# Expert matmuls in an encoder block: high and low products in alternating order, left-over rows turned at full height, the second expert's rows prepared during the first

## The chip, the cores and the metric

The kernel runs on one core of one Trainium2 chip. The metric is device time in microseconds (us) of one execution. Six things work side by side in a core: TensorE (PE in the profile; its weight loads are listed apart as PEld), VectorE (DVE), ScalarE (ACT), GpSimd (POOL), SyncE (SP, which here only issues transfers) and the DMA engines. Each engine runs its own list of instructions in order and waits for semaphores that the others raise.

## The reference, cut to what matters

One encoder block on 1,040 rows (16 meta tokens and 1,024 tokens) of width 1,024, float32. Differential attention and a pooling mixer come first and then an expert-choice mixture. The change is in the mixture:

```python
def _expert_choice_ffn(h, w_router, w_gate, w_up, w_down):
    cap = EXPERT_CAPACITY_FACTOR * L // N_EXPERTS            # 2 * 1040 // 16 = 130 rows
    aff = softmax(h @ w_router)
    gates, idx = lax.top_k(swapaxes(aff, 1, 2), cap)
    xg = h[idx]                                              # 16 experts x 130 rows x 1024
    a = silu(xg @ w_gate) * (xg @ w_up)                      # w_gate, w_up: 16 x 1024 x 2048
    y = (a @ w_down) * gates                                 # w_down: 16 x 2048 x 1024
    return zeros(L, D).at[idx].add(y)
```

Each of the 16 experts takes its own 130 rows, 128 and 2 left over, and three weight matrices of 8 MB each.

## The kernel before, in words

Everything up to the routing takes about 740 us. From there on the 16 experts are computed one after another.

**Precision.** float32 products are built of two parts. A weight tile `raw` is cut by ScalarE into a high part `w_hi` (float32r, `cut_hi`, L887) and by VectorE into a low part `w_lo` (bfloat16, the difference, `cut_lo`, L1235). The rows are cut in the same way: `x_hl` holds high and low side by side (130 + 130 columns), `x_bf` the rows in bfloat16. TensorE multiplies `w_hi` by all 260 columns of `x_hl` (L1587) and `w_lo` by the 130 of `x_bf` (L1590). The last two steps of the sum, high plus low columns, are made by ScalarE (`take_part`, L896, out of PSUM) and VectorE (`add_parts`, L1242).

**Units.** Weights come in 192 chunks of 1,024 x 512 (2 MB), eight of gate and up and four of down for each expert. A chunk is two units of 256 columns, and a unit two tiles of 128 columns. `products` does a unit: for each tile 8 high products and then 8 low ones (one for each 128 of the 1,024 inputs), all into one PSUM bank; the two tiles of a unit lie in two neighbouring banks, and three such pairs of banks (0 to 5) go round. There are 384 units.

**Order of the work.** TensorE does `gate_up(0)`, then `gate_up(1)`, `down(0)`, `gate_up(2)`, `down(1)` and so on: 16 units of gate and up, 8 of down. ScalarE and VectorE cut each unit four units ahead of TensorE (`ahead`), in their own lists and between their other work: four buffers each of `w_hi` and `w_lo`, and four of `raw`. In `gate_up`, POOL multiplies silu by up (`hidden`: `act_f` L639, `a_bf` L640), ScalarE copies the high part of it (`hidden_hi`, L910), and POOL makes the low part (L642). The two lists interlock: ScalarE's `cut_hi` of every fourth unit stands behind a `hidden_hi`, that is behind POOL's `act_f`.

**Rows of an expert.** POOL gathers them by indirect DMA: 128 rows into `xg` and 2 into `xgx`. TensorE turns them (`x_transposes`, three parts b = 0, 1, 2 with 3, 3 and 2 blocks of 128 columns, in PSUM banks 6, 7 and 6): for each block one turn of `xg` (L1560) and one of the two rows of `xgx` (L1561). The third part waits until VectorE has read the first out of bank 6 (`xl_ready`). ScalarE copies high part and bfloat16 (`take_x`, L919, L920), VectorE subtracts for the low part (L1270). For expert e + 2 this is done within `down(e)`, after its units 0 and 3; for expert 1 it is done between `gate_up(0)` and `gate_up(1)`. There is one set of `x_hl` and `x_bf`. Results are turned back (`y_transposes`, L1575) within a later `gate_up`.

## Time and profile before

| | us |
|---|---|
| median of 3 runs | 2034.25 (2032.78 to 2040.07) |
| the profiled execution | 2033.44 |
| its span, first to last instruction | 2031.7 |
| TensorE busy in the span | 1810.5 (89%) |
| VectorE busy | 1552.2 (76%) |
| ScalarE busy | 1313.9 (65%) |
| POOL busy | 840.5 (41%) |
| mean granted clock of TensorE | 0.953 of full speed |

The page of the profile gives busy time by engine and by group of instructions; a view by stages gives the same for stretches of time, with the granted clock (1.00 is 2.4 GHz, 0.50 is 1.2 GHz) and the DMA engines' share; the timeline lists instructions one by one, and puts equal ones in a row together. Matmuls overlap: a recorded matmul lasts longer than the step to the next one, and steps are read from start to start. The span is made of about 740 us before the experts, where TensorE is often idle, and about 1,290 us of experts, the output's last transfer included.

### The profile page before, as it was taken

What the parts mean: (1) busy time and instruction counts of PE and PEld (TensorE: products, weight loads), DVE (VectorE), ACT (ScalarE), POOL (GpSimd) and SP (SyncE); (2) the same over time, 40 slices, a digit from 0 to 9 for tenths busy, and PEclk for the clock granted to TensorE, in tenths of its full rate; (3) what the DMA queues carried; (4) which work ended last, traced back from release to release, by engine and by line L of the source; (5) the groups of instructions that cost most, each with busy time, mean ns of one, the idle gap of its engine ahead of it and who ended that gap; (6) DMA issues with size and microseconds to landing.
All of it is one profiled execution on the core that took longest, in us unless ns stands there. A gap on an engine that the chain in (4) does not pass through costs nothing.

```text
span 2031.7 us, 37674 instructions
## 1 busy us (share of the span) xinstructions
PE 1810.5 (89%) x15654; PEld 1611.5 (79%) x15654; DVE 1552.2 (76%) x1558; ACT 1313.9 (65%) x1736; POOL 840.5 (41%) x578
## 2 busy tenths in 40 slices
PE   4999869999689119899999999999999999999994
PEld 3798747676545009799999999999999999999994
DVE  5139977888763876688888888888888888888882
ACT  5126666777622206677877877877877877878772
POOL 1045640000021024636556556455466465465351
PEclk9999989999889559899999999999999999999997
DMA  5012284241154226799999999999999999999994
GB/s 191 15 49 78 89 177 128 59 90 54 42 176 168 86 93 219 263 344 326 354 331 352 352 326 351 354 324 348 353 327 349 353 325 351 355 324 353 344 321 125
DMA packets 243177, 488.56 MB, mean 240 GB/s; under 512 B 9296, under 2 KB 28368, under 8 KB 242816
## 3 DMA queue, kind: packets, MB, share of 16 engines
q1 hardware_dynamic: 233920, 456.33, 63.3%
q0 software_dynamic: 9088, 29.83, 6.8%
q8 instruction: 124, 2.03, 0.4%
q14 instruction: 45, 0.37, 0.1%
HBM read 456.31 MB, written 34.01 MB: 241 GB/s over the span
## 4 chain that ended last, share of the span: by engine, by line
PE 72%; DVE 12%; ACT 6%; issue 5%; POOL 3%; DMA 2%; SPq 0%; DVEq 0%; ACTq 0%; POOLq 0%
PE PS L1587 34%; PE PS L1590 16%; PE PS L1522 3%; PE PS L1365 3%; PE PS L1350 3%; PE PS L1441 2%; PE PS L1389 2%; DVE tmp_r L1090 2%; PE PS L1421 2%; ACT w_hi L887 2%; PE PS L1404 2%; PE PS L1575 1%; PE PS L1560 1%; POOL act_f L639 1%; DMA w_out_r<-in_w_out 1%
## 5 line engine op out<-in xcount | busy, mean ns | idle before, releaser
L1235 DVE TENSOR_TENSOR w_lo<-raw,w_hi 128x2048 bf16<-128x2048 f32 x384 | 917.6, 2396 | 193.0 <-ACT w_hi L887 192.9
L887 ACT ACTIVATE w_hi<-raw 128x2048 fp32r<-128x2048 f32 x384 | 731.3, 1909 | 40.2 <-PE PS L1590 36.4
L1587 PE MATMUL PS<-x_hl,w_hi 128*128 128x260 f32 x4096 | 618.6, 293 | 4.9 <-DVE gate_s L1242 2.5
L1587 PEld LDWEIGHTS PS<-x_hl,w_hi 128*128 128x128 f32 x4096 | 523.0, 190 | 5.9 <-DVE w_lo L1235 2.9
L639 POOL TENSOR_TENSOR act_f<-silu,up_s 128x260 f32<-128x260 f32 x128 | 194.6, 1521 | 383.7 <-issue 370.4
L1590 PE MATMUL PS<-x_bf,w_lo 128*128 128x130 bf16 x4096 | 329.4, 222 | 0.0
L1587 PE MATMUL PS<-a_hl,w_hi 128*128 128x260 f32 x2048 | 308.5, 293 | 0.0
L1587 PEld LDWEIGHTS PS<-a_hl,w_hi 128*128 128x128 f32 x2048 | 261.2, 189 | 0.7 <-DVE w_lo L1235 0.2
L1590 PEld LDWEIGHTS PS<-x_bf,w_lo 128*128 128x128 bf16 x4096 | 239.3, 98 | 26.4
L642 POOL TENSOR_TENSOR a_hl<-act_f,a_hl 128x260 fp32r<-128x260 f32 x128 | 177.3, 1386 | 116.0 <-ACT a_hl L910 116.0
L896 ACT ACTIVATE low_sum<-PS 128x260 f32<-128x260 f32 x320 | 122.7, 383 | 132.5 <-PE PS L1590 131.9
L640 POOL TENSOR_TENSOR a_bf<-silu,up_s 128x260 bf16<-128x260 f32 x128 | 185.0, 1445 | 0.0
L1590 PE MATMUL PS<-a_bf,w_lo 128*128 128x130 bf16 x2048 | 164.2, 222 | 0.0
L1590 PEld LDWEIGHTS PS<-a_bf,w_lo 128*128 128x128 bf16 x2048 | 119.1, 98 | 12.0
L625 POOL TENSOR_TENSOR out_r<-out_r,hp_r 128x1024 f32<-128x1024 f32 (+1 forms) x9 | 21.5, 2388 | 212.0 <-DMA hp_r<-sums 211.9
L910 ACT ACTIVATE a_hl<-act_f 128x260 fp32r<-128x260 f32 x128 | 53.0, 414 | 84.7 <-POOL act_f L639 84.7
L1365 PE MATMUL PS<-hT_hi,w_in_hi 128*128 128x346 f32 (+1 forms) x288 | 98.8, 343 | 2.9 <-issue 2.9
L768 ACT ACTIVATE aT_hi<-PS 128x384 fp32r<-128x384 f32 (+1 forms) x108 | 49.5, 458 | 70.5 <-PE PS L1404 69.6
L605 POOL DMA_INDIRECT xg<-table,idx x16 | 45.6, 2848 | 117.2 <-DVE gat L1228 93.4
L1389 PE MATMUL PS<-stk 128*128 128x348 f32 (+1 forms) x432 | 85.8, 348 | 9.2 <-DMA stk<-parts 4.8
L1365 PE MATMUL PS<-hT_lo,w_in_hi 128*128 128x346 f32 (+1 forms) x288 | 93.2, 324 | 0.0
L1365 PE MATMUL PS<-hT_hi,w_in_lo 128*128 128x346 f32 (+1 forms) x288 | 93.0, 323 | 0.0
(160 smaller groups left out, 2508.3 us busy)
## 6 DMA issues: line engine op xcount, KB each, us to landing
raw<-in_w_gate SPq DMA_DIRECT2D x64, 2048.0 KB, 11.6
raw<-in_w_up SPq DMA_DIRECT2D x64, 2048.0 KB, 9.8
raw<-in_w_down SPq DMA_DIRECT2D x64, 2048.0 KB, 8.9
stk<-parts POOLq DMA_DIRECT2D x24, 520.0 KB, 9.5
w_raw<-in_w_in SPq DMA_DIRECT2D x12, 512.0 KB, 4.4
parts<-stage SPq DMA_DIRECT2D x16, 346.0 KB, 3.0
w_out_r<-in_w_out SPq DMA_DIRECT2D x2, 2048.0 KB, 19.8
sums<-out_half SPq DMA_DIRECT2D x16, 256.0 KB, 2.0
```

What stands on the lines that cost most here:

```text
L639: pool.tensor_tensor(act_f[u][:], gate[:], up_s[u][:], ALU.mult).then_inc(a_pool, 1)
L640: pool.tensor_tensor(a_bf[e % 2][:, fs, :], gate[:], up_s[u][:], ALU.mult).then_inc(a_pool, 1)
L642: pool.tensor_tensor(a_hl[e % 2][:, fs, CAP:2 * CAP], act_f[u][:], a_hl[e % 2][:, fs, 0:CAP].bitcast(F32), ALU.subtract).then_inc(a_pool, 1)
L887: act.activation(w_hi[n % CUT][:], raw[g % RAW][:, :, 256 * u:256 * u + 256], ACT.Copy).then_inc(hi_ready, 1)
L896: act.activation(low_sum[g % 2][:], PS[:, b:b + 2, CAP:2 * CAP], ACT.Copy).then_inc(part_ready, 1)
L1235: dve.tensor_tensor(w_lo[n % CUT][:], raw[g % RAW][:, :, 256 * u:256 * u + 256], w_hi[n % CUT][:].bitcast(F32), ALU.subtract).then_inc(lo_ ...
L1350: ins = pe.matmul(PS[0:R, t % 4, :], h, w[:, k, :], start=k == 0 and n == 0, stop=k == KD - 1 and n == 2)
L1365: ins = pe.matmul(PS[:, i % 4, 0:WID[c]], w, h, start=k == 0 and n == 0, stop=k == KD - 1 and n == 2)
L1389: ins = pe.matmul(PS[0:R, 3 * m + c, 0:CHW], stk[b][:, m, n, P * q:P * q + R], stk[b][:, m, 2, CHS * c:CHS * c + CHW], start=n == 0, stop= ...
L1522: ins = pe.matmul(PS[0:R, 2 * (t % 2) + half, :], mixT[:, k, P * t:P * t + R], w_out_sb[half][:, k, :], start=k == 0, stop=k == HEADS - 1)
L1587: pe.matmul(PS[:, bank, 0:2 * CAP], hi[:, k, cols], of_hl[:, k, :], start=begins and k == 0, stop=False, skip_group_check=True)
L1590: ins = pe.matmul(PS[:, bank, 0:CAP], lo[:, k, cols], of_bf[:, k, :], start=False, stop=ends and k == KD - 1, skip_group_check=True)
```

## The change

Three edits, all in the mixture.

In `products`, a unit's first tile is still high, then low; the second is now low, then high. The next unit begins with high again, so that in TensorE's list two high blocks and two low blocks stand next to each other.

The two left-over rows are now turned by a plain matmul that takes all 128 partitions of `xgx` as weights, against two columns of the identity. For this POOL sets `xgx` to zero once, before it waits for the routing, and `xgx` is laid at a place that nothing else uses by then.

Expert 1's rows get buffers of their own, `x1_hl` and `x1_bf` (they lie where `yT`, `y` and `yx` are used later), and are turned and cut within `gate_up(0)`: TensorE after its units 1, 2 and 4, ScalarE and VectorE after theirs of 2, 3 and 5.

```diff
-        xg_r, xgx_r, y_r, yx_r = (next_at(n, [D]) for n in ("xg", "xgx", "y", "yx"))
+        y_r, yx_r = next_at("y", [D]), next_at("yx", [D])
+        xg_r, xgx_r = next_at("xg", [D]), next_at("xgx", [D])
+        x1_hl = at("x1_hl", early_x, [KD, 2 * CAP], F32R)
+        x1_bf = at("x1_bf", early_x + 8 * KD * CAP, [KD, CAP], BF16)
...
+        def x_of(e):
+            return (x1_hl, x1_bf) if e == 1 else (x_hl, x_bf)
...
+            pool.memset(xgx_r[:, :], 0.0).then_inc(xgx_zero, 1)
+            pool.wait_ge(xgx_zero, 1)
             pool.wait_ge(route_ready, 4)
...
+                    if e == 0 and n in (2, 3):
+                        take_x(1, n - 2)
+                    if e == 0 and n == 5:
+                        take_x(1, 2)
...
-                else:
-                    for b in range(3):
-                        take_x(1, b)
...
-                    ins = pe.transpose(PS[:, 6 + b % 2, to + P:to + CAP], xgx[:, k * P:(k + 1) * P],
-                                       ident[0:CAPX, 0:CAPX])
+                    ins = pe.matmul(PS[:, 6 + b % 2, to + P:to + CAP], xgx_r[:, k * P:(k + 1) * P], ident[:, 0:CAPX],
+                                    start=True, stop=True)
...
-                for t in range(2):
-                    bank, cols = 2 * (g % 3) + t, slice(P * t, P * t + P)
-                    for k in range(KD):
-                        pe.matmul(PS[:, bank, 0:2 * CAP], hi[:, k, cols], of_hl[:, k, :],
-                                  start=begins and k == 0, stop=False, skip_group_check=True)
-                    for k in range(KD):
-                        ins = pe.matmul(PS[:, bank, 0:CAP], lo[:, k, cols], of_bf[:, k, :],
-                                        start=False, stop=ends and k == KD - 1, skip_group_check=True)
+                b, one, two = 2 * (g % 3), slice(0, P), slice(P, 2 * P)
+                for k in range(KD):
+                    pe.matmul(PS[:, b, 0:2 * CAP], hi[:, k, one], of_hl[:, k, :],
+                              start=begins and k == 0, stop=False, skip_group_check=True)
+                for k in range(KD):
+                    pe.matmul(PS[:, b, 0:CAP], lo[:, k, one], of_bf[:, k, :],
+                              start=False, stop=ends and k == KD - 1, skip_group_check=True)
+                for k in range(KD):
+                    pe.matmul(PS[:, b + 1, 0:CAP], lo[:, k, two], of_bf[:, k, :],
+                              start=begins and k == 0, stop=False, skip_group_check=True)
+                for k in range(KD):
+                    ins = pe.matmul(PS[:, b + 1, 0:2 * CAP], hi[:, k, two], of_hl[:, k, :],
+                                    start=False, stop=ends and k == KD - 1, skip_group_check=True)
                 ins.then_inc(unit_done, 1)
...
-                    products(2 * gate_up_chunk(e) + n, gate_up_group(e) + n, x_hl, x_bf, True, True)
+                    products(2 * gate_up_chunk(e) + n, gate_up_group(e) + n, *x_of(e), True, True)
+                    if e == 0 and n in (1, 2):
+                        x_transposes(1, n - 1)
+                    if e == 0 and n == 4:
+                        x_transposes(1, 2)
```

TensorE's list at the end of `gate_up(0)` before, its last unit and the turns of expert 1's rows that follow it (L1587 and L1590 are the high and low products, L1560 and L1561 the turns):

```order
L1587 MATMUL PS<-x_hl,w_hi_105 128x260 x8
L1590 MATMUL PS<-x_bf,w_lo_109 128x130 x8
L1587 MATMUL PS<-x_hl,w_hi_105 128x260 x8
L1590 MATMUL PS<-x_bf,w_lo_109 128x130 x8
L1560 MATMUL PS<-cst,xg 128x128
L1561 MATMUL PS<-cst,xgx 128x2
L1560 MATMUL PS<-cst,xg 128x128
```

TensorE's list now, units 0 and 1 of `gate_up(0)` and the first turns of expert 1's rows (L1603 and L1612 are the high products of the two tiles, L1606 and L1609 the low ones, L1577 and L1578 the turns):

```order
L1603 MATMUL PS<-x_hl,w_hi_102 128x260 x8
L1606 MATMUL PS<-x_bf,w_lo_106 128x130 x8
L1609 MATMUL PS<-x_bf,w_lo_106 128x130 x8
L1612 MATMUL PS<-x_hl,w_hi_102 128x260 x8
L1603 MATMUL PS<-x_hl,w_hi_103 128x260 x8
L1606 MATMUL PS<-x_bf,w_lo_107 128x130 x8
L1609 MATMUL PS<-x_bf,w_lo_107 128x130 x8
L1612 MATMUL PS<-x_hl,w_hi_103 128x260 x8
L1577 MATMUL PS<-cst,xg 128x128
L1578 MATMUL PS<-cst,xgx 128x2
```

In a unit, high and low now meet twice instead of three times, and the next unit's high block follows a high block; the turns stand after unit 1 and no longer after unit 15.

VectorE's list before, where `gate_up(0)` ends and `gate_up(1)` begins (L1242 are the sums out of PSUM, L1235 the low cuts of weights, L1270 the low parts of expert 1's rows):

```order
L1242 TENSOR_TENSOR up_s_121<-PS,low_sum_117 128x260
L1235 TENSOR_TENSOR w_lo_109<-raw_99,w_hi_105 128x2048
L1270 TENSOR_TENSOR x_hl<-PS,x_hl 128x3x130 x2
L1270 TENSOR_TENSOR x_hl<-PS,x_hl 128x2x130
L1242 TENSOR_TENSOR gate_s_118<-PS,low_sum_116 128x260
```

VectorE's list now, steps 2 to 5 of `gate_up(0)` (the same three operations are L1257, L1250 and L1286; `x_hl` stands for expert 1's buffer here too):

```order
L1257 TENSOR_TENSOR up_s_120<-PS,low_sum_116 128x260
L1250 TENSOR_TENSOR w_lo_108<-raw_101,w_hi_104 128x2048
L1286 TENSOR_TENSOR x_hl<-PS,x_hl 128x3x130
L1257 TENSOR_TENSOR up_s_121<-PS,low_sum_117 128x260
L1250 TENSOR_TENSOR w_lo_109<-raw_101,w_hi_105 128x2048
L1286 TENSOR_TENSOR x_hl<-PS,x_hl 128x3x130
L1257 TENSOR_TENSOR gate_s_118<-PS,low_sum_116 128x260
L1250 TENSOR_TENSOR w_lo_106<-raw_98,w_hi_102 128x2048
L1257 TENSOR_TENSOR gate_s_119<-PS,low_sum_117 128x260
L1250 TENSOR_TENSOR w_lo_107<-raw_98,w_hi_103 128x2048
L1286 TENSOR_TENSOR x_hl<-PS,x_hl 128x2x130
```

The three row operations have moved from the end of the first expert's list into the middle of its cuts and sums; ScalarE's six copies (L919, L920) move in the same way.

## Rows read from the trace of the kernel before

**Rows 1.** Table by stages: us, busy (instructions) by engine, clock, DMA share, GB/s.
```profile
800.00:830.00 30.00, 19.13 (x170) 16.98 (x169) 20.20 (x18) 17.91 (x26) 17.84 (x15) 0.81 0.88 318
1000.00:1100.00 100.00, 100.00 (x1050) 95.45 (x1049) 85.98 (x63) 78.32 (x91) 63.94 (x38) 1.00 0.97 347
```
**Rows 2.** Groups from 740 us on: count, busy us, mean ns, idle before and releasers.
```profile
L1235 DVE TENSOR_TENSOR w_lo<-raw,w_hi 128x2048 bf16<-128x2048 f32 x384 | 917.6, 2396 | 193.0 <-ACT w_hi L887 192.9
L887 ACT ACTIVATE w_hi<-raw 128x2048 fp32r<-128x2048 f32 x380 | 723.9, 1909 | 37.9 <-PE PS L1590 36.4
```
**Rows 3.** TensorE's timeline, narrow windows in one tile: start, us, instructions left.
```profile
774.82 1.20 PE L1587 MATMUL PS<-x_hl,w_hi 128*128 128x260 f32 x8
...
775.02 1.00 PE L1587 MATMUL PS<-x_hl,w_hi 128*128 128x260 f32 x7
...
775.87 0.64 PE L1590 MATMUL PS<-x_bf,w_lo 128*128 128x130 bf16 x8
...
776.05 0.45 PE L1590 MATMUL PS<-x_bf,w_lo 128*128 128x130 bf16 x5
...
776.32 1.20 PE L1587 MATMUL PS<-x_hl,w_hi 128*128 128x260 f32 x8
```
**Rows 4.** Timeline of weight loads in the same tile.
```profile
774.80 1.01 PEld L1587 LDWEIGHTS PS<-x_hl,w_hi 128*128 128x128 f32 x8
775.86 0.47 PEld L1590 LDWEIGHTS PS<-x_bf,w_lo 128*128 128x128 bf16 x8
```
**Rows 5.** TensorE's timeline, score matmuls of the attention, two to a bank.
```profile
401.05 1.44 PE L1389 MATMUL PS<-stk 128*128 128x348 f32 x8
```
**Rows 6.** Timeline of turns: rows of x (128 and 2), and results y.
```profile
1342.82 0.33 PE L1560 MATMUL PS<-cst,xg 128*128 128x128 f32 x1
...
1343.08 0.13 PEld L1561 LDWEIGHTS PS<-cst,xgx 2*128 2x128 f32 x1
...
1343.23 0.33 PE L1560 MATMUL PS<-cst,xg 128*128 128x128 f32 x1
...
1372.76 1.04 PE L1575 MATMUL PS<-cst,yT 128*128 128x128 f32 x8
```
**Rows 7.** TensorE's timeline between the first and the second expert.
```profile
825.25 0.47 PE L1560 MATMUL PS<-cst,xg 128*128 128x128 f32 x1 [8.14 <-DVE x_hl L1270]
...
827.74 2.10 PE L1587 MATMUL PS<-x_hl,w_hi 128*128 128x260 f32 x8 [1.22 <-DVE x_hl L1270]
```
**Rows 8.** Timelines of VectorE and TensorE: the loop in the first expert, first down unit.
```profile
808.52 2.63 DVE L1235 TENSOR_TENSOR w_lo<-raw,w_hi 128x2048 bf16<-128x2048 f32 x1 [2.56 <-ACT w_hi L887]
...
822.13 2.59 DVE L1235 TENSOR_TENSOR w_lo<-raw,w_hi 128x2048 bf16<-128x2048 f32 x1 [2.54 <-ACT w_hi L887]
...
811.64 1.20 PE L1587 MATMUL PS<-x_hl,w_hi 128*128 128x260 f32 x8 [1.52 <-DVE gate_s L1242]
...
878.12 1.19 PE L1587 MATMUL PS<-a_hl,w_hi 128*128 128x260 f32 x8
```
**Rows 9.** Gather of expert 1: its issue, landing time of all, TensorE after unit 1.
```profile
760.99 0.97 POOL L605 DMA_INDIRECT xg<-table,idx  x1 [10.84 <-PE PS L1561]
...
xg<-table,idx POOLq DMA_INDIRECT x16, 9.2
...
770.34 1.20 PE L1587 MATMUL PS<-x_hl,w_hi 128*128 128x260 f32 x8
```
**Rows 10.** Timeline around the third part of x turns in a steady expert.
```profile
1353.35 1.02 DVE L1270 TENSOR_TENSOR x_hl<-PS,x_hl 128x390 fp32r<-128x390 f32 x2
...
1353.96 0.33 PE L1560 MATMUL PS<-cst,xg 128*128 128x128 f32 x1
```
**Rows 11.** Chain of waits, two of its pieces in the next expert: start, us, what.
```profile
1386.82 1.26 ACT w_hi L887
...
1430.46 0.56 DVE x_hl L1270
```

More of the change, by code:

```diff
@@ L247, in block_kernel @@
         act_f = [next_at(f"act_f{i}", [2, CAP]) for i in (0, 1)]
+        early_x = place[0]
         yT = next_at("yT", [KD, CAP])
-        xg_r, xgx_r, y_r, yx_r = (next_at(n, [D]) for n in ("xg", "xgx", "y", "yx"))
+        y_r, yx_r = next_at("y", [D]), next_at("yx", [D])
+        xg_r, xgx_r = next_at("xg", [D]), next_at("xgx", [D])
+        x1_hl = at("x1_hl", early_x, [KD, 2 * CAP], F32R)
+        x1_bf = at("x1_bf", early_x + 8 * KD * CAP, [KD, CAP], BF16)
+        assert early_x + 10 * KD * CAP <= place[0]
         xg, xgx, y_sb, yx_sb = xg_r[:, :], xgx_r[0:CAPX, :], y_r[:, :], yx_r[0:CAPX, :]
+        def x_of(e):
+            return (x1_hl, x1_bf) if e == 1 else (x_hl, x_bf)
         assert place[0] <= SMALL
@@ L327, in block_kernel @@
             sem(n) for n in ("s_gath", "s_gathx", "xg_tr", "x_ready", "xl_ready"))
+        xgx_zero = sem("xgx_zero")
         hi_ready, lo_ready, unit_done, part_ready, sum_ready, silu_ready, ahi_ready = (
@@ L918, in take_x @@
                 act.wait_ge(xg_tr, 3 * e + b + 1)
-                act.activation(x_hl[:, ks, 0:CAP], src, ACT.Copy).then_inc(x_ready, 1)
-                act.activation(x_bf[:, ks, :], src, ACT.Copy).then_inc(x_ready, 1)
+                of_hl, of_bf = x_of(e)
+                act.activation(of_hl[:, ks, 0:CAP], src, ACT.Copy).then_inc(x_ready, 1)
+                act.activation(of_bf[:, ks, :], src, ACT.Copy).then_inc(x_ready, 1)
             def take_y(e, rest):
@@ L1269, in take_x @@
                 dve.wait_ge(x_ready, 2 * (3 * e + b) + 2)
-                dve.tensor_tensor(x_hl[:, ks, CAP:2 * CAP], src, x_hl[:, ks, 0:CAP].bitcast(F32), ALU.subtract
+                of_hl = x_of(e)[0]
+                dve.tensor_tensor(of_hl[:, ks, CAP:2 * CAP], src, of_hl[:, ks, 0:CAP].bitcast(F32), ALU.subtract
                                   ).then_inc(xl_ready, 1)
@@ L1284, in gate_up @@
                     ahead(2 * gate_up_chunk(e) + n)
+                    if e == 0 and n in (2, 3):
+                        take_x(1, n - 2)
+                    if e == 0 and n == 5:
+                        take_x(1, 2)
             def down(e):
@@ L1305, in _ @@
                     down(e - 1)
-                else:
-                    for b in range(3):
-                        take_x(1, b)
         @block.tensor
@@ L1623, in _ @@
                     down(e - 1)
-                else:
-                    for b in range(3):
-                        x_transposes(1, b)
             y_transposes(E - 1, 0)
```

## The prediction

> **What bounds the kernel now.** I read the table by stages first, then the groups by line, then TensorE's timeline around the one long gap and inside a tile, and last the chain of waits through one expert.
>
> By stages, the expert part (from 762 us to the end) is TensorE's: in 1000 to 1100 us it is busy 100.00 of 100 us, while the DMA engines show a share of 0.97 and VectorE 86 us [rows 1]. The one visible hole is between the first and the second expert: in 800 to 830 us TensorE is busy 19.13 us, at a mean granted clock of 0.81. The weights are not what is waited for: ScalarE, first to touch a loaded chunk, was idle 37.9 us ahead of its w_hi copies, and 36.4 of that ended on TensorE, none on a transfer [rows 2]. The other thing to see in rows 2 is that VectorE waited 193 us in all for those ScalarE copies. That is a loop beside TensorE, and it decides what a faster TensorE is worth.
>
> **The change, part by part.** It has three edits: the order of high and low blocks, the full-height left-over rows, and expert 1's rows prepared early.
>
> *Order of the blocks.* A unit (half a chunk of weights) has two tiles, each 8 high products (128x260, w_hi) and 8 low ones (128x130, w_lo). One tile takes 776.32 - 774.82 = 1.50 us [rows 3]; over many units it is 1.49. Inside the high block the first step is 775.02 - 774.82 = 0.20 us, and the next seven take 775.87 - 775.02 = 0.85, 0.12 each. In the low block the first three steps take 0.18, 0.06 each. So 8 x 0.12 + 8 x 0.059 = 1.43, and the two changes of kind cost some 0.065 us in a tile, nearly all of it where low turns into high. The cause fits the weight loads: 8 f32 loads take 1.01 us, 8 bf16 loads 0.47 [rows 4]. A 0.12 us load hides under a high product, and not under a low one of 0.06. New: high, low | low, high, so that half of the changes of kind fall away: 0.065 us a unit, and 384 units (one w_lo each, rows 2) would give 25 us if TensorE alone set the time.
>
> The same excess might come from the change of PSUM bank instead, which in this kernel always comes with low-to-high; then the edit brings nothing. The score matmuls speak against it: they take a new bank at every second call, and 8 of them take 1.44 us [rows 5], which less a recorded tail of 0.32 is 0.160 a step. Their 348 columns at 2.4 GHz are 0.145; with 0.05 more at every second step it would be 0.17 or above. Bounds: 0 (bank), 0.065 (value taken, from the nearest rows), 0.10 if a unit's edge costs more than the steps show. A loss is excluded, as the new neighbours (high-high and low-low over two banks) are steps that the rows show without excess.
>
> A rule of the Trainium skill speaks against this edit: "TensorE: Matmul & The Clock Gate", LDWEIGHTS, has a load last as long as its column count over 1.2 GHz whatever the rest, 107 ns for both kinds. By that, low products would also step by 0.107 and the order would be worth nothing, as in the bank case; rows 3 have low steps of 0.06, so the trace disagrees for bf16. The same page's section on fast weight load makes 128 bf16 columns the quicker case, and its 107 ns against 54 ns of streaming would leave 0.053 us at each low-to-high, an estimate close to what the rows give.
>
> *Left-over rows at full height.* A turn of 128 rows plus one of 2 rows takes 1343.23 - 1342.82 = 0.41 us, and the 2-row weights are only loaded 1343.08 - 1342.82 = 0.26 us after the big turn began [rows 6]. Turns of equal height run on without that: 8 take 1.04 us, less a tail of 0.28 they step by 0.11. New, both have 128 rows. I take 0.11 for the big one and 0.11 for the 2-column product (its weights are f32 at full height, and such loads step by 0.12), together 0.22: a saving of 0.19 a pair, 8 pairs an expert. Bounds: 0.17 from below; from above 0.41 (height was not the reason) or some 0.6, if a true f32 product loads its weights more slowly than these turns do. The POOL memset of xgx stands ahead of POOL's wait for the routing, in time that it has nothing else to do in; it costs nothing.
>
> The same page (Part 3, "What overlaps and what doesn't") says that a weight load overlaps running matmuls only when it goes to other rows of the array. By that the 2-row loads should be the hidden ones and the full-height ones exposed, and the edit would gain nothing. Rows 6 show the opposite: equal heights overlap, and the 2-row load comes late.
>
> *Expert 1 prepared early.* Now TensorE, after its unit 15, turns expert 1's rows, waits 8.14 us for VectorE (x_hl; the third part needs bank 6 back), waits 1.22 more, and starts unit 16 at 827.74 with its clock down: the first 8 high products take 2.10 us [rows 7], against 1.20 in rows 3. The 9.4 us of waits go, some 1.5 us of slow clock with them, and 1.5 of turning. But all of this isn't kept. In the first expert VectorE, ScalarE and POOL run in a loop of 822.13 - 808.52 = 13.61 us for four units [rows 8]: POOL's act_f waits behind VectorE's w_lo, ScalarE's copy behind that, and VectorE then idles 2.55 us for w_hi. TensorE needs 8 tiles of 1.49, 11.9, for four and already waited on it (1.52 us at 811.64). The hole lets these engines lay up four cut units, which expert 1 then spends. Without it expert 1 runs at the loop's pace too: from unit 15 at 811.64, 17 units on, 811.64 + 17/4 x 13.61 = 869.5 for the first down unit, plus 0 to 3 us for the nine x copies now inserted in the loop (1.5 taken): 871.0. It started at 878.12 [rows 8]. Gain: 7.1 us. The one new wait is that for expert 1's rows, with the whole of TensorE's products queued behind it. Their gather starts at 760.99 and the median one lands 9.2 us after its issue, with the DMA engines nearly full: 770.2 at the latest; TensorE comes for them when unit 1 ends, at 770.34 [rows 9]. I cost it at nothing; late by a microsecond or two it would still cost little, since the loop and not TensorE sets the pace there.
>
> *What the steady experts keep.* In every expert TensorE turns the next rows' third part (n = 3 of down) after VectorE's x_hl. In before it arrives when VectorE does: x_hl starts at 1353.35 with two pieces of 0.5, TensorE's turn at 1353.96 [rows 10]. So there is no slack at that point. The chain of waits shows one full round: it leaves TensorE at 1386.82 for w_hi on ScalarE, and stays with ScalarE, POOL and VectorE until x_hl at 1430.46 [rows 11]. That stretch of 44 us doesn't get shorter with faster products. The rest, 1353.96 to 1386.6, is TensorE's: 32.6 us less two pairs (0.8) and sixteen y turns (1.75) is 30.0, ten units. So a round gives 10 x 0.065 + 2 x 0.19 = 1.03 us, not 24 x 0.065 + 8 x 0.19 = 3.1; TensorE waits the other 2 us at x_hl. There are 14 such rounds (experts 2 to 15 are turned so): 14.4 us. After the last of them some 24 of the last 40 units follow TensorE: 1.6 us.
>
> Sum: 7.1 + 14.4 + 1.6 = 23.1 us. The profiled execution took 2033.44 us (span 2031.7), so 2010.3; the median is 0.8 above it, so **2011 us**.
>
> **The rivals.**
> - *The order brings nothing* (bank or the loads' equal length): 7.1 + 14 x 0.38 = 12.4 us, 2022 us. For it: bank and kind change together everywhere in these products. Against it: rows 5.
> - *TensorE sets the pace throughout*, because the loop gives way: 14 x 3.1 = 43.4, the whole hole with its clock 12.4, and 4 to 5 us for the other units: 60 us, 1974 us. For it: VectorE is busy only 86 of 100 us. Against it: rows 8 and 11, where it idles in waits that TensorE doesn't end. A part of the way is as possible (1995).
> - *The left-over product gains nothing or costs more*, as by the skill's rule above: without the 14 x 0.38, 2016 us; at 0.6 a pair, 2022.
> - *Slower: one more blocked act_f a round.* POOL's act_f ends late whenever it comes just behind the start of a w_lo, and each such case costs VectorE 2.54 to 2.56 us (rows 8). Earlier arrivals of TensorE's units shift the order in which ScalarE serves them. If this makes one more case in the stretch that sets the round, a round costs 2.55 more: 14 x 2.55 = 35.7 against 23.1, 2047 us. It decides from 1.65 us a round on. Against it: the stretch is already in that pattern for its four last units, and faster products only give its engines earlier releases.
>
> DMA isn't a rival of its own: a round moves 25.2 MB of weights and 1.1 MB of rows, in 75.7 us 347 GB/s, what rows 1 already have at 0.97.
>
> **How the numbers follow.** Forecast 0.68, no gain from the order 0.12, TensorE throughout or half of it 0.10, the left-over product without gain or dearer 0.04, slower 0.06. The forecast's own range: 0.03 to 0.10 us a unit is 5 us either way, the start 5 to 11, so 2002 to 2020. For 8 in 10 it reaches to the no-gain case and part of the way to the fast one: 1996 to 2024. Under 0.5% (10 us, about what a measurement of this kernel can tell from no change) lie the edges of the first two cases: faster 0.88, same 0.06, slower 0.06.
>
> **What would show it.** Right: a unit of 2.92 us in place of 2.99; pairs of turns at 0.2 to 0.25; no gap near 815 and no granted clock under full after 768; TensorE idle some 2 us an expert ahead of the third x turn, ended by VectorE's x_hl; a round of 75.7 instead of 76.7 us; TensorE waits for gate_s or w_lo in expert 1. Wrong: a unit still at 2.99 (order), no idle time at x_hl and rounds under 74.5 (loop), or two VectorE waits of 2.5 us more in a round (the slower case).

## The result, and the profile after

Over four executions each on the same chips the changed kernel took 2053.18 us (2051.24 to 2059.85), the kernel before 2035.45 (2032.78 to 2040.07): a ratio of 1.0091, 95% interval 1.0061 to 1.0120. It is slower by 18 us where 24 us of gain were forecast; the time lies outside the range. Its profiled execution took 2051.24 us. Single executions of one kernel lie up to some 10 us apart, much of it ahead of the experts: in the profiled ones of this text the first unit begins at 759.3 to 763.6 us (nine) or at 767.3 to 770.2 us (five), so rounds are compared beside the medians.

The page of the changed kernel: busy time, shares of the chain that ended last, and the two groups that answer to [rows 2].

```profile
PE 1789.9 (87%) x15782; PEld 1624.1 (79%) x15782; DVE 1545.2 (75%) x1558; ACT 1307.5 (64%) x1736; POOL 814.7 (40%) x579
...
PE 44%; DVE 15%; issue 14%; ACT 12%; POOL 12%; DMA 2%; ACTq 0%; SPq 0%; DVEq 0%; POOLq 0%
...
L1250 DVE TENSOR_TENSOR w_lo<-raw,w_hi 128x2048 bf16<-128x2048 f32 x384 | 908.9, 2374 | 208.8 <-ACT w_hi L899 206.9
L899 ACT ACTIVATE w_hi<-raw 128x2048 fp32r<-128x2048 f32 x384 | 731.4, 1909 | 59.3 <-PE PS L1612 56.6
```

TensorE is busy for less time (1789.9 us against 1810.5), and so are VectorE, ScalarE and POOL; only the waits grew. TensorE ended 72% of the chain before and ends 44% now.

The table by stages, same columns as [rows 1]:

```profile
800.00:830.00 30.00, 27.21 (x300) 26.39 (x298) 24.40 (x20) 20.38 (x26) 22.35 (x15) 1.00 0.89 315
1000.00:1100.00 100.00, 95.77 (x1037) 93.47 (x1036) 81.11 (x60) 74.68 (x88) 57.89 (x39) 1.00 0.92 328
```

The hole after the first expert is closed, at full clock. But the steady stretch, where TensorE was busy 100.00 of 100 us, now has 4.2 us of idle time in 100. The waits of TensorE, as a table of the stretch from 860 to 1960 us (what waited, for what: us in all, times, longest), say which:

```profile
PE PS L1577 <- DVE x_hl L1286: 27.8, 14, 2.0
PE PS L1603 <- DVE gate_s L1257: 16.6, 14, 1.7
```

The same table of the kernel before, from 870 us:

```profile
PE PS L1560 <- DVE x_hl L1270: 1.3, 2, 1.0
PE PS L1587 <- DVE gate_s L1242: 0.4, 1, 0.4
```

Two waits in each of 14 rounds. The first is the forecast one, at the third part of the x turns. The second was not forecast for the steady experts.

**The three edits by themselves.** TensorE's timeline of the changed kernel: the four blocks of unit 16, then the first x turns of expert 1 (three pairs from 767.27 to 768.09), and the first down unit.

```profile
811.89 1.11 PE L1603 MATMUL PS<-x_hl,w_hi 128*128 128x260 f32 x8
812.85 0.64 PE L1606 MATMUL PS<-x_bf,w_lo 128*128 128x130 bf16 x8
813.33 0.63 PE L1609 MATMUL PS<-x_bf,w_lo 128*128 128x130 bf16 x8
813.77 1.20 PE L1612 MATMUL PS<-x_hl,w_hi 128*128 128x260 f32 x8
...
767.27 0.27 PE L1577 MATMUL PS<-cst,xg 128*128 128x128 f32 x1
...
767.66 0.28 PE L1578 MATMUL PS<-cst,xgx 128*128 128x2 f32 x2
...
768.09 1.08 PE L1603 MATMUL PS<-x_hl,w_hi 128*128 128x260 f32 x7
...
866.22 1.13 PE L1603 MATMUL PS<-a_hl,w_hi 128*128 128x260 f32 x8
```

A unit steps by 2.92 us (median of all; 2.987 before), which is the forecast's 2.92 for 2.99. The two low blocks are 0.48 and 0.44 us. A pair of turns takes (768.09 - 767.27) / 3 = 0.27 us against 0.41 [rows 6]; 0.22 was taken, with bounds of 0.17 and 0.6. The missing 0.05 is that each 2-column product is listed as two matmuls (x2), 0.07 a step, where one of 0.11 was taken. The turns come at 767.27 with no wait for the gather, and the first down unit comes 866.22 - 759.30 = 106.9 us after the first unit, 116.2 before: 9.3 us won at the start. All three edits do what they say. The loss is in the rounds.

**Where the round went.** A round runs from unit k to unit k + 24; 13 of them, from unit 32 on, take 998.8 us before and 1025.3 after, 76.83 and 78.87 each. (Before, the first of the 13 takes 77.8 and the others 76.75.) The forecast was 75.7. The chain of waits through one round after (start, us, what), the counterpart of [rows 11]:

```profile
1196.97 0.56 DVE x_hl L1286
...
1229.71 1.41 ACT w_hi L899
...
1234.41 0.75 POOL act_f L651
1235.16 2.53 POOL a_bf L652
1237.88 2.76 POOL a_hl L654
1240.64 2.76 POOL act_f L651
...
1274.78 0.56 DVE x_hl L1286
```

And the chain before, behind 1386.82 of [rows 11], with POOL's `a_hl` as its third piece:

```profile
1391.53 0.74 POOL act_f L639
1392.27 2.54 POOL a_bf L640
1394.99 0.69 POOL a_hl L642
1395.68 2.75 POOL act_f L639
```

The round has two stretches. TensorE's, from x_hl to the release of w_hi, went from 1386.82 - 1353.35 = 33.47 us to 1229.71 - 1196.97 = 32.74. The one of ScalarE, POOL and VectorE, from there to the next x_hl, went from 43.64 to 45.07. The round of [rows 11] is the longest of those before, though. The one ahead of it is like the other eleven; its second stretch begins at this copy of ScalarE's and ends at 1353.35 [rows 10]:

```profile
1310.12 1.91 ACT L887 ACTIVATE w_hi<-raw 128x2048 fp32r<-128x2048 f32 x1
```

That is 43.23 us. Over the 13 rounds the first stretch takes 33.48 us before and, where the clock stays full, 32.72 after; the second takes 43.2 us in twelve rounds and 43.64 in one before, 45.1 in twelve and 45.3 in one after. The means are 43.27 and 45.08, so the second stretch is 1.81 us longer. The lists of the three engines in it, laid one over the other from its start, agree to 0.2 us up to POOL's low part `a_hl`, which takes 2.76 us in place of 0.69. POOL's next `act_f` starts 2.08 us later, ScalarE's copy of it 1.96, and from some 20 us on everything is 1.8 us late, to the end.

Why the same subtraction of 128x260 takes four times as long is seen with VectorE's `w_lo` beside it. Timelines of POOL and VectorE before:

```profile
1394.99 0.69 POOL L642 TENSOR_TENSOR a_hl<-act_f,a_hl 128x260 fp32r<-128x260 f32 x1
...
1395.04 2.78 DVE L1235 TENSOR_TENSOR w_lo<-raw,w_hi 128x2048 bf16<-128x2048 f32 x1 [0.28 <-ACT w_hi L887]
```

and after:

```profile
1237.88 2.76 POOL L654 TENSOR_TENSOR a_hl<-act_f,a_hl 128x260 fp32r<-128x260 f32 x1
...
1237.79 2.29 DVE L1250 TENSOR_TENSOR w_lo<-raw,w_hi 128x2048 bf16<-128x2048 f32 x1
```

Before, POOL begins 0.05 us ahead of VectorE: POOL takes 0.69, and VectorE 2.78. After, VectorE begins 0.09 us ahead: it takes 2.29, and POOL 2.76. Counted from the start of POOL's act_f, w_lo begins after 1395.04 - 1391.53 = 3.51 us before and 3.38 after. ScalarE's `low_sum` waits for TensorE there, and comes 0.13 us earlier because two units are 0.067 us shorter each; w_hi and w_lo follow it, and 0.13 us decide who is first. It is so in every round: in all 14 before, POOL begins 0.05 to 0.06 us ahead and a_hl takes 0.7 us; in all 14 after, VectorE begins ahead (by 0.09 to 0.10 us, in one by 0.30) and a_hl takes 2.75 to 2.77. The Trainium skill ("SBUF — State Buffer", SBUF: two separate sides) tells of a port pair that VectorE and GpSimd share under an exclusive lock: for operations with two inputs in SBUF, whoever starts first holds it for the whole instruction, and the other blocks. The rows agree: after, a_hl ends 0.56 us after w_lo does. An instruction of POOL's that starts just behind a w_lo, and so takes over 2 us, is called caught below.

**The clock.** The second loss is in no term of the forecast. TensorE's timeline at a third turn, and under it the stretch from 1118.80 us in the table by stages:

```profile
1118.29 0.33 PE L1577 MATMUL PS<-cst,xg 128*128 128x128 f32 x1 [2.01 <-DVE x_hl L1286]
...
1118.98 2.08 PE L1603 MATMUL PS<-a_hl,w_hi 128*128 128x260 f32 x8
```

```profile
1118.80:1122.20 3.40, 3.40 (x24) 3.30 (x24) 3.40 (x4) 0.97 (x1) 2.92 (x2) 0.50 1.05 255
```

TensorE was idle 2.01 us; right behind it the granted clock falls from 1.00 to 0.50 (1.2 GHz) for 3.4 us, and 8 high products take 2.08 us. Rounds with such a dip take 79.3 us, rounds without 77.8: 1.5 us each. In 860 to 1960 us there are nine dips, each right at or behind a wait of 2.0 us for x_hl and one of them 6.8 us long; five more such waits have no dip behind them; the kernel before has none there.

### The profile page after: what moved, and what is told of

Same layout as the page of the kernel before. It is cut to its first block, busy times and chain, and to the rows that moved or that the text cites. A ratio compares the mean times of both kernels' runs of the same rounds, so it can differ in the third digit from the quotient of the medians.

```text
span 2049.4 us, 37932 instructions
## 1 busy us (share of the span) xinstructions
PE 1789.9 (87%) x15782; PEld 1624.1 (79%) x15782; DVE 1545.2 (75%) x1558; ACT 1307.5 (64%) x1736; POOL 814.7 (40%) x579
## 4 chain that ended last, share of the span: by engine, by line
PE 44%; DVE 15%; issue 14%; ACT 12%; POOL 12%; DMA 2%; ACTq 0%; SPq 0%; DVEq 0%; POOLq 0%
PE PS L1612 8%; PE PS L1603 8%; POOL act_f L651 7%; ACT w_hi L899 6%; DVE w_lo L1250 5%; PE PS L1606 4%; PE PS L1609 4%; PE PS L1539 3%; PE PS L1382 3%; PE PS L1367 3%; PE PS L1458 2%; PE PS L1406 2%; DVE tmp_r L1105 2%; PE PS L1438 2%; POOL a_hl L654 2%
## 5 line engine op out<-in xcount | busy, mean ns | idle before, releaser
L1250 DVE TENSOR_TENSOR w_lo<-raw,w_hi 128x2048 bf16<-128x2048 f32 x384 | 908.9, 2374 | 208.8 <-ACT w_hi L899 206.9
L1603 PE MATMUL PS<-x_hl,w_hi 128*128 128x260 f32 x2048 | 292.0, 285 | 25.0 <-DVE gate_s L1257 23.8
L1612 PE MATMUL PS<-x_hl,w_hi 128*128 128x260 f32 x2048 | 308.8, 293 | 0.0
L1603 PEld LDWEIGHTS PS<-x_hl,w_hi 128*128 128x128 f32 x2048 | 263.5, 189 | 28.9 <-DVE w_lo L1250 27.3
L1612 PEld LDWEIGHTS PS<-x_hl,w_hi 128*128 128x128 f32 x2048 | 260.2, 189 | 0.0
L1606 PE MATMUL PS<-x_bf,w_lo 128*128 128x130 bf16 x2048 | 164.4, 222 | 0.0
L1609 PE MATMUL PS<-x_bf,w_lo 128*128 128x130 bf16 x2048 | 161.1, 220 | 0.0
L652 POOL TENSOR_TENSOR a_bf<-silu,up_s 128x260 bf16<-128x260 f32 x128 | 156.4, 1222 | 0.0
L1612 PE MATMUL PS<-a_hl,w_hi 128*128 128x260 f32 x1024 | 155.9, 295 | 0.0
L1603 PE MATMUL PS<-a_hl,w_hi 128*128 128x260 f32 x1024 | 152.7, 293 | 1.3 <-DVE w_lo L1250 1.3
L1603 PEld LDWEIGHTS PS<-a_hl,w_hi 128*128 128x128 f32 x1024 | 137.5, 197 | 1.5 <-DVE w_lo L1250 1.5
L1612 PEld LDWEIGHTS PS<-a_hl,w_hi 128*128 128x128 f32 x1024 | 132.3, 191 | 0.0
L1609 PEld LDWEIGHTS PS<-x_bf,w_lo 128*128 128x128 bf16 x2048 | 129.8, 98 | 0.0
L1606 PEld LDWEIGHTS PS<-x_bf,w_lo 128*128 128x128 bf16 x2048 | 119.3, 98 | 12.8
```

Of the source, the lines that this page charges most:

```text
L652: pool.tensor_tensor(a_bf[e % 2][:, fs, :], gate[:], up_s[u][:], ALU.mult).then_inc(a_pool, 1)
L1250: dve.tensor_tensor(w_lo[n % CUT][:], raw[g % RAW][:, :, 256 * u:256 * u + 256], w_hi[n % CUT][:].bitcast(F32), ALU.subtract).then_inc(lo_ ...
L1603: pe.matmul(PS[:, b, 0:2 * CAP], hi[:, k, one], of_hl[:, k, :], start=begins and k == 0, stop=False, skip_group_check=True)
L1606: pe.matmul(PS[:, b, 0:CAP], lo[:, k, one], of_bf[:, k, :], start=False, stop=ends and k == KD - 1, skip_group_check=True)
L1609: pe.matmul(PS[:, b + 1, 0:CAP], lo[:, k, two], of_bf[:, k, :], start=begins and k == 0, stop=False, skip_group_check=True)
L1612: ins = pe.matmul(PS[:, b + 1, 0:2 * CAP], hi[:, k, two], of_hl[:, k, :], start=False, stop=ends and k == KD - 1, skip_group_check=True)
```

## The experiments

The first four take the change apart.

**order_only**: the kernel before with the new order of the blocks alone.

```diff
-                for t in range(2): ...               # high, low | high, low
+                8 high, 8 low into bank b            # as the changed kernel
+                8 low, 8 high into bank b + 1
```

> The kernel before with the new order of high and low blocks alone. Phase theory (faster units make VectorE, ScalarE and POOL fall into their 13.6 us loop four units earlier, so a round gets longer): units of 2.92 us, TensorE idle ahead of the third x turn, rounds of 77.5 to 79 us against 76.7, 15 to 35 us slower than before. Start theory (the lost reserve of expert 1 spoils all later rounds): rounds of 75.7 us, 15 us faster.

**turns_only**: the kernel before with full-height left-over rows alone, POOL's memset of `xgx` and its new place included.

```diff
-                    ins = pe.transpose(PS[...], xgx[:, k * P:(k + 1) * P], ident[0:CAPX, 0:CAPX])
+                    ins = pe.matmul(PS[...], xgx_r[:, k * P:(k + 1) * P], ident[:, 0:CAPX], start=True, stop=True)
```

> The kernel before with the left-over rows turned at full height alone. Both theories: a pair of turns 0.25 us for 0.41, rounds of 76.4 us, 3 to 6 us faster, as six of the eight pairs stand where TensorE then waits for x_hl anyway. If the shift of TensorE by 1.2 us is enough to change the phase, rounds over 77 us and slower than before.

**early_only**: the kernel before with expert 1's rows in buffers of their own and prepared within `gate_up(0)`.

```diff
+                    if e == 0 and n in (1, 2):
+                        x_transposes(1, n - 1)
+                    if e == 0 and n == 4:
+                        x_transposes(1, 2)
```

> The kernel before with expert 1's rows prepared early and in buffers of their own, nothing else. Phase theory: expert 1's first down unit starts 6 to 10 us earlier, rounds stay at 76.7 us, 6 to 10 us faster than before. Start theory: rounds of 78 us and more from expert 2 on, about 20 us slower.

**no_order**: the changed kernel with the old order of the blocks.

```diff
-                8 high, 8 low into bank b
-                8 low, 8 high into bank b + 1
+                for t in range(2): ...               # high, low | high, low
```

> The changed kernel with the old order of blocks (early preparation and full-height turns kept). Phase theory: rounds of 76.4 us, 10 to 15 us faster than before. Start theory: as slow as the changed kernel, 18 us over before.

Measured beside 2037.11 us for the kernel before:

| | median (range), us | ratio, 95% interval | mean round, us |
|---|---|---|---|
| order_only | 2067.32 (2060.27 to 2068.78) | 1.0141 [1.0116, 1.0167] | 78.53 |
| turns_only | 2033.73 (2028.11 to 2039.91) | 0.9988 [0.9971, 1.0004] | 76.80 |
| early_only | 2028.89 (2025.20 to 2035.11) | 0.9963 [0.9947, 0.9978] | 76.93 |
| no_order | 2026.94 (2023.76 to 2030.29) | 0.9949 [0.9930, 0.9969] | 76.78 |

(Mean round: 12 rounds from unit 56 to unit 344; before 76.75, after 78.83.) The loss comes with the order alone, 30 us; the other two edits bring 10 together. *early_only* gives 8 us. *turns_only* gives nothing that can be told from zero: most of what the turns win is waited at x_hl, 11.7 us over 14 times. In *order_only* the caught POOL instruction is there again (VectorE, then POOL):

```profile
1416.29 2.29 DVE L1235 TENSOR_TENSOR w_lo<-raw,w_hi 128x2048 bf16<-128x2048 f32 x1
...
1416.37 2.77 POOL L642 TENSOR_TENSOR a_hl<-act_f,a_hl 128x260 fp32r<-128x260 f32 x1
```

*turns_only*, with the old order, has one round out of 13 in which the same thing happens. Timelines of VectorE and POOL there:

```profile
1547.05 2.41 DVE L1239 TENSOR_TENSOR w_lo<-raw,w_hi 128x2048 bf16<-128x2048 f32 x1
...
1547.27 2.74 POOL L646 TENSOR_TENSOR a_hl<-act_f,a_hl 128x260 fp32r<-128x260 f32 x1
```

In this round the second stretch takes 45.31 us, in the others 43.2 (one 43.65), and TensorE waits 1.75 us at the x_hl that ends it, with a dip of the clock behind. The round takes 80.06 us where the others take 76.4 to 76.9: 2.07 us are the stretch and 1.5 the clock. *early_only*, *no_order* and *x3_4_no_order*, all with the old order, have one such round each, with a_hl at 2.74 to 2.76 us and the stretch at 45.3. So the caught a_hl lengthens the stretch without the new order too.

If the cause is the time at which things meet and not the order as such, then the new order at the old pace must give the old time.

**new_padded**: *order_only* with an idle low product in every unit, between its tiles. Its start flag stands between the parts of one sum, and the result lacks a part of that sum; the run is of use for its time alone.

```diff
+                pe.matmul(PS[:, b, 2 * CAP:3 * CAP], lo[:, 0, one], of_bf[:, 0, :], start=True, stop=True,
+                          skip_group_check=True)
```

> The kernel before with the new order and one idle low product (59 ns) added in each unit, written to PSUM columns that nobody reads. Speed theory (the shorter unit shifts the phase of the loop): units of 2.98 us as before, rounds back at 76.7, within 3 us of the kernel before, no dips of the clock. Order theory (something in the order itself, where the high block ends a unit, delays the others): rounds stay at 78 us and the kernel is 20 to 30 us slower than before.

Measured: 2036.65 us (2034.02 to 2042.02) against 2033.97, ratio 1.0019 [1.0002, 1.0036]; rounds 76.84, no dip, and a_hl takes 0.7 us in all 14 rounds. The new order with 0.06 us added in each unit (2.99 us, as before the change) is some 30 us faster than without. At the old pace the order costs nothing.

**half_padded**: the same idle product only ahead of every second unit that begins a sum. Units of 2.98 and 2.92 us were meant to alternate.

```diff
+                if begins and n % 2 == 0:
+                    pe.matmul(PS[:, b, 2 * CAP:3 * CAP], lo[:, 0, one], of_bf[:, 0, :], start=True, stop=True,
+                              skip_group_check=True)
```

> The kernel before with the new order, and one idle low product (59 ns) ahead of every second unit that begins a sum (10 of the 24 units of a round; their step is 2.98 us, the others' 2.92). Which way the phase theory goes depends on where POOL's a_hl meets VectorE's w_lo: if it is still caught, a_hl takes 2.76 us at that place, TensorE leaves the chain of waits for 45 us a round, and rounds are 78 to 78.6 us; if it slips past, 0.7 us, 43.6 us and rounds of 76.3. A time in proportion to the padding (77.4 us) would speak against a phase and for a smooth cost of the order.

Measured: 2031.16 us (2028.17 to 2038.17) against 2038.40, ratio 0.9974 [0.9954, 0.9993]; rounds 76.60, no dip. TensorE does more than in *order_only* and the kernel is 36 us faster. The starts of three units in a row, the first and the third with the idle product:

```profile
1401.19 1.21 PE L1589 MATMUL PS<-x_hl,w_hi 128*128 128x260 f32 x8
...
1404.20 1.12 PE L1589 MATMUL PS<-x_hl,w_hi 128*128 128x260 f32 x8
...
1407.17 1.21 PE L1589 MATMUL PS<-x_hl,w_hi 128*128 128x260 f32 x8
```

Two units take 5.98 us, which is what two take in the kernel before (2 x 2.987), and not 5.90: ahead of a unit the idle product also brings a change from low to high back. So in `gate_up` this run has the old pace again, as *new_padded* has, and no pace between the two was tried. Timelines of POOL and VectorE at the same place:

```profile
1391.88 0.70 POOL L642 TENSOR_TENSOR a_hl<-act_f,a_hl 128x260 fp32r<-128x260 f32 x1
...
1391.93 2.79 DVE L1235 TENSOR_TENSOR w_lo<-raw,w_hi 128x2048 bf16<-128x2048 f32 x1 [0.28 <-ACT w_hi L887]
```

The 0.28 us of wait for w_hi are back, and POOL is first again.

The next two ask what the wait at x_hl and the dips cost, by giving VectorE one unit more of time for the third part.

**x3_4**: the changed kernel, the third x turn after unit 4 of `down` in place of unit 3, its copies and subtraction after unit 5.

```diff
-                    if n == 3 and e < E - 2:
+                    if n == 4 and e < E - 2:
                         x_transposes(e + 2, 2)
...
-                    if n == 4 and e < E - 2:
+                    if n == 5 and e < E - 2:
                         take_x(e + 2, 2)
```

> The changed kernel with the third part of the x turns one unit later (after unit 4 of down, copies after 5). If TensorE's wait at that turn is what ties it to the others: the wait of 1.4 us and the dips go, rounds of 74 to 76 us, 25 to 50 us under the changed kernel. If the loop's pace sets the round anyway: the idle time only moves to w_lo or gate_s and rounds stay over 77 us.

**x3_4_before**: the same move in the kernel before.

> The kernel before with the third x turn one unit later. TensorE doesn't wait there before, and is busy 100% of a round: 0 to 2 us of difference, rounds 76.7, by either theory. If rounds change it is the phase of the others that this moves.

Measured beside 2033.97 us: x3_4 2018.23 (2016.37 to 2018.38), ratio 0.9921 [0.9902, 0.9940], rounds 75.84, no dip. x3_4_before 2031.79 (2028.46 to 2038.63), ratio 0.9991 [0.9976, 1.0007], rounds 76.58. The move is worth 35 us in the changed kernel and about nothing in the one before, where TensorE hardly waited there. It frees nothing in the other engines: a_hl is still caught in all 14 rounds and the second stretch still takes 45.1 us, but only 30.8 us of TensorE's work lie between its ends now, in place of 32.7. What TensorE still waits for in x3_4, from 860 to 1960 us:

```profile
PE PS L1603 <- DVE gate_s L1257: 19.4, 16, 1.7
PE PS L1603 <- DVE w_lo L1250: 1.3, 1, 1.3
```

**abf_scalar**: the changed kernel, `a_bf` made by ScalarE as a copy of `act_f`; POOL has 128 instructions fewer.

```diff
-                pool.tensor_tensor(a_bf[e % 2][:, fs, :], gate[:], up_s[u][:], ALU.mult).then_inc(a_pool, 1)
...
+                act.activation(a_bf[e % 2][:, 4 * q + 2 * u:4 * q + 2 * u + 2, :], act_f[u][:], ACT.Copy
+                               ).then_inc(abf_ready, 1)
```

> The changed kernel with a_bf made by ScalarE as a copy of act_f (0.4 us) and no longer by POOL, so that a third of POOL's operations that can get caught behind w_lo go. Theory of the blocked POOL operations: fewer waits of VectorE for w_hi, rounds of 75.5 to 77 us, 15 to 45 us under the changed kernel. If ScalarE is the narrow engine of the loop, its 0.4 us more a step make rounds longer than 78 us.

Measured: 2034.23 us (2031.50 to 2038.63) against 2033.97, ratio 1.0009 [0.9997, 1.0021]; rounds 77.40. Its waits of TensorE from 860 to 1960 us:

```profile
PE PS L1579 <- DVE x_hl L1288: 26.0, 14, 2.0
PE PS L1605 <- DVE gate_s L1259: 2.0, 1, 2.0
```

The wait for gate_s is gone but for one, that for x_hl stays, and with it the dips. The second stretch takes 43.7 us in place of 45.1. This is 19 us less than the changed kernel: it brings the time of the kernel before back and no gain yet. The next three runs let both ends of the round give way.

**x3_4_no_order**, **x3_4_abf** and **x3_4_abf_no_order** put these together: the later third turn with the old order; the later third turn and ScalarE's a_bf with the new order; and the same with the old one. Their edits are those above.

> The changed kernel with the old order of blocks and the third x turn one unit later. If speed of units still only shifts the phase once the turn no longer waits: rounds of 75.5 us by TensorE's own sum (24 x 2.987 + 8 x 0.25 + 1.75), faster than with the new order (75.8), 2005 to 2018 us. If the order is worth its 0.067 us a unit there: rounds over 76 and 5 us or more slower than with the new order (2018 us).

> The changed kernel with the third x turn one unit later and a_bf made by ScalarE. Theory of the blocked POOL operations: the waits for gate_s (1.3 us a round) go, since with a_bf on ScalarE TensorE didn't have them, and rounds are 74 to 75.3 us, 2000 to 2012 us in all. If ScalarE's added 0.4 us a step weighs more: over 75.8 us a round and over 2018 us.

> The fastest version so far (third x turn one unit later, a_bf by ScalarE, 1992.7 us) with the old order of blocks. If the new order is worth its 0.067 us a unit as soon as the other engines no longer tie TensorE down: rounds of 75.5 to 75.7 us by TensorE's own sum against 74.4, about 15 to 25 us slower, 2008 to 2018 us. If units of 2.99 us again suit the loop better: within 5 us of 1992.

| | median (range), us | before, us | ratio, 95% interval | mean round, us |
|---|---|---|---|---|
| x3_4_no_order | 2012.23 (2009.33 to 2015.27) | 2038.40 | 0.9868 [0.9839, 0.9897] | 75.68 |
| x3_4_abf | 1992.66 (1990.76 to 1998.32) | 2038.40 | 0.9782 [0.9752, 0.9812] | 74.41 |
| x3_4_abf_no_order | 2009.87 (2008.59 to 2013.62) | 2035.48 | 0.9870 [0.9841, 0.9899] | 75.60 |

With the third turn moved alone, the new order is still 6 us slower than the old one in the medians (2018.23 and 2012.23; against the kernel before of their own measurement it is 10 us), and their rounds are alike (75.84 and 75.68): the wait for gate_s, 1.1 us in most rounds, takes what the order gives. With a_bf on ScalarE too the order is worth 17 us, 1.19 a round. One round of x3_4_abf in the table by stages:

```profile
1041.10:1115.50 74.40, 74.40 (x811) 72.89 (x809) 63.20 (x48) 62.04 (x77) 32.28 (x21) 1.00 1.00 356
```

and all waits of TensorE that it has left from 860 to 1960 us:

```profile
PE PS L1605 <- DVE gate_s L1259: 2.0, 1, 2.0
PE PS L1605 <- DVE w_lo L1252: 1.3, 1, 1.3
PE PS L1605 <- DVE x_hl L1288: 0.2, 1, 0.2
```

TensorE is busy for the whole round, and the DMA engines' share is 1.00 at 356 GB/s. This version is 2.2% faster than the kernel before; its next bound is not known from these runs, since TensorE and the transfers are both full.

## Why the prediction was wrong, by its own steps

**The step that failed** is "That stretch of 44 us doesn't get shorter with faster products", together with what was built on it, that the round can only gain. The stretch got longer, from 43.27 to 45.08 us in the mean. (The 43.64 that the prediction read is the longest of 13 rounds; twelve take 43.2.) It was treated as a fixed sum of durations, but two of them, POOL's a_hl and VectorE's w_lo, depend on which starts first, and the margin was 0.05 us. The prediction had this mechanism among its rivals ("one more blocked act_f a round") and gave it 0.06, because "faster products only give its engines earlier releases". That argument was wrong: an earlier release of ScalarE's w_hi is just what put w_lo ahead of a_hl. The instruction caught was a_hl and not act_f, and it lengthened the stretch by 1.81 us a round, less than the 2.55 it was priced at. Even so it is more than the 1.65 us a round from which, by the prediction's own sum, the gain is lost; the clock came on top.

From one release of w_hi to the next, 13 rounds take 76.74 us before and 78.87 after, where 75.71 was forecast (1.03 less). The 3.16 us between come out as follows:

| | us a round |
|---|---|
| the stretch off TensorE, 45.08 for 43.27 | 1.81 |
| the clock: seven rounds 1.5 longer, one 3.1, over 13 | 1.05 |
| TensorE's stretch 0.76 shorter, not 1.03 | 0.27 |

The sum is 3.13. Counted from unit 32, the 13 rounds took 26.5 us more than before, where 13.4 less were forecast: 40 us. The 40 units behind them took 3.1 us more than before where 2.6 less were forecast, another 5.7. Against that stand the start, 9.3 instead of 7.1, and a first unit 2.6 us earlier in this execution: 40 + 5.7 - 2.2 - 2.6 = 41 us, the distance between a forecast of -23.1 and the measured +17.8.

**The clock** was left out as a cost. The prediction counted on TensorE idling 2 us an expert at x_hl and costed it as those 2 us. Rows 7 had shown that an idle stretch brings the half clock (there after 8 us), and the text used this only for the hole that goes away; "no granted clock under full after 768" stood among its signs of being right. *x3_4* has neither the x_hl wait nor dips and is 35 us faster than the changed kernel, 3.0 us a round. That the idle time brings the dips is so shown by taking it away. *turns_only* shows the same from the other side: from 860 to 1960 us it waits 0.65 us at x_hl in most rounds and 1.8 in two, and has one dip, behind one of these two. The length of the wait is not all of it: *x3_4* waits 1.1 us or more for gate_s in each round without a dip, *order_only* waits 1.1 for gate_s and 1.2 for x_hl and dips in every third round, and of the changed kernel's 14 waits of 2.0 us nine have a dip. What decides between them is open.

**The gate_s wait**, 1.2 us in 14 rounds, was forecast for expert 1 only. It comes with the caught a_hl: the changed kernel, *order_only* and *x3_4* have both in every round; where a_hl is caught in one round or none, there are one or two such waits. So TensorE waits 3.2 us a round in all, and that 2.0 of it fall on x_hl, as forecast, is luck. Where the wait at x_hl is there too, the gate_s wait lies inside the 45 us that TensorE would wait out anyway; *abf_scalar* without it still waits 26.0 us at x_hl, though its round is 1.4 us shorter. Without the wait at x_hl, it is the only wait left in the round (*x3_4*).

**What came as forecast:** the unit (2.92), the cause (a change from low to high, not of bank: the new order keeps all changes of bank and loses half of those of kind, and half of the excess is gone), the full-height turns (0.27 a pair, where 0.22 was taken), the gather in time, and the early rows (9.3 us from first unit to first down unit where 7.1 was forecast, 8 us in the median of *early_only*). TensorE's own work in a round is 74.4 us now, as x3_4_abf shows, and was 76.7: 2.3 less, where 3.1 had been worked out (the pairs give 0.14 each and not 0.19, and the first unit behind a group of turns stays near 3.0 us). The rival that TensorE sets the pace throughout, at 1974 us, did not come about; the nearest run, 1992.66 us, needs two edits more. One reading of the prediction was off without touching the sum: by the rule on overlap that it takes from the Trainium skill ("TensorE: Matmul & The Clock Gate", Part 3, "What overlaps and what doesn't"), the 2-row loads are not hidden either, as their 2 rows lie within the 128 of the running turn. Their late start [rows 6] agrees with that rule, and the full-height loads that step by 0.11 us do not.

The two theories of the experiments were that the round's engines meet in another order (phase), and that the new order has a cost of its own on TensorE. *new_padded* and *half_padded* decide for the first: slower units, faster kernel. The single caught rounds of the runs with the old order show the same without any padding. What no run shows is what it would bring to free the later blocked instructions of the round (act_f at 2.7 us, in both kernels): *x3_4_abf* has 39 instructions of POOL over 2 us in place of 108, but also one instruction less on POOL and one more on ScalarE in each step. POOL's act_f, a_bf and a_hl over 2 us number 123 before and 108 after, so a count of them would have pointed the wrong way: what counts is which of them is caught.

## What to carry to other kernels

When two engines' durations depend on who starts first, a stretch of the chain is not a constant: before a release is moved, look up how close the starts of such pairs are in the chain that sets the round, and price both outcomes. A wait planned on TensorE can have two costs, itself and the half clock behind it. And here an edit that shortened TensorE's units, where it already met VectorE at the same moment, had to go together with edits that gave the other engines room: alone the order cost 30 us, and with the third turn one unit later and a_bf on ScalarE it gave 17.

## What the runs showed of the hardware

- POOL's subtraction of 128x260 f32 takes 0.69 us when it starts 0.05 us ahead of VectorE's w_lo, and 2.76 us when it starts 0.09 us behind; w_lo takes 2.78 and 2.29 us in the two cases. The loss is 2.07 us for POOL one way, 0.49 for VectorE the other.
- At a wait of 2.01 us the granted clock fell to 0.50 for 3.4 us, though TensorE had been busy for all but 1.1 us of the 75 us before; each dip cost 1.5 us, and nine of 14 such waits had one.
- Weights of full height follow on a turn faster than weights of 2 rows: 0.27 us against 0.41 a pair, though the full-height product is listed as two matmuls.
